# The input stage of a two-layer streaming encoder: other buffers, another order

## The chip, the cores and the metric

The kernel runs on one core of a Trainium2 chip. The metric is the device time of one execution in microseconds (us), the median of several; lower is better. All data is float32. Each product is made of three matmuls in fp32r, because both factors are split in a high part (a rounded copy) and a low part (what is left): high by high, high by low, low by high.

## The reference, cut to what matters

512 positions, 1024 features. Only the first mixer is touched by the change:

```
z = rms_norm(x) @ w_in                     # 1024 -> 4 x 512: a_x, a_g, b_u, b_v
a_x = causal_dwconv(a_x, conv_w, conv_b)   # 4 taps
r = sigmoid(a_x @ w_r + b_r); i = sigmoid(a_x @ w_i + b_i)
a = exp(-8 r softplus(-lam)); u = sqrt(1 - a*a) * (i * a_x)
h = scan(h = a*h + u over positions)
y_a = h * gelu(a_g)
v = layer_norm(gelu(b_v))                  # over the 512 features of each position
y_b = gelu(b_u) * (masked w_s over 128-position blocks applied to v, + b_s)
x = x + concat(y_a, y_b) @ w_out
```

Behind it come a gated MLP with a width-3 convolution, a chunked band attention, a second MLP and a last norm. They take the rest of the time and stay as they are.

## The kernel before, in words

Features lie on partitions: x is eight tiles of 128 features by 512 positions. A norm scales a tile by its gain on ScalarE (`norm_hi`, xh), VectorE makes the low part (`norm_lo`, xl, L722), squares and their sum (`norm_square` L436, `norm_add` L729) give 1/rms (`rstd`), which is multiplied in only after the projection.

Weights come in units of 128 by 1024. Every unit has four steps, each in its engine's order: the load into one of 6 raw buffers (SyncE, `load_unit`, waits for the low half of the unit 6 before), the high half on ScalarE (`split_hi`, L424, into one of 3 slots, waits until TensorE has used the unit 3 before), the low half on GpSimd (`split_lo`, L345 and L346, two instructions), and 24 matmuls on TensorE (`whole` or `tiles`, L1096 to L1098: 8 k tiles by 3 products). Semaphores w_hi, w_lo and w_used count units. All queues are written out by hand and run in order, so a unit's high half sits behind whatever ScalarE was given before it.

Units before: 0-3 a_x, 4-7 b_v, 8 gates (w_r, w_i), 9-12 b_u, 13 the first of a_g, 14 the spatial weights (w_s), 15-17 the rest of a_g, 18 on the output projection. PSUM has 8 banks of 128 by 512: MIX_BANKS take the projections in turn, and VectorE moves each out to SBUF times rstd (`scaled_out`, L788); SIDE_BANKS take gates, the transposes of b_v (L1195: layer norm wants positions on partitions) and the spatial products.

VectorE does the four taps in SBUF (L800 to L803), the low parts of the convolution result (`conv_lo`) and of half of v, layer norm (L837, L839), the scans (`recurrence`, L846 and L847), the sums with b_s (L875) and all products. `decay_rate` computes softplus(-lam) in small dependent steps between the sum of squares and the root. Scans 1 to 3 stand behind the spatial products, each followed by its gated product (L862). ScalarE does the gelus in SBUF, sigmoids, exp, tanh and roots, and loads a table when the function's set changes. The first table load stands behind the wait for the first weights. At the start ScalarE and VectorE take the x tiles with LAG = 5: from tile 5 on each tile's split is followed by the square and add of an earlier one. TensorE runs 14 warm-up matmuls, then unit 0 as the x tiles come, then unit 1. The output projection takes y tiles in the order 4-7 (y_b), then 0-3 (y_a), the first two units as the tiles come (`residual_start`); the y tiles' parts come from ScalarE (`split_y`, L534) and GpSimd (`y_split_lo`, L374), whose queues also hold the splits of units 17 to 21.

## Time and profile before

| | |
|---|---|
| median of 3 runs | 1139.53 us (1139.44 to 1141.24) |
| profiled execution: span of its instructions | 1138.7 us |
| TensorE busy | 1108.9 us, 97% |
| VectorE, ScalarE, GpSimd busy | 685.9, 430.3, 535.6 us |
| DMA | 115.08 MB, mean 101 GB/s |

All profile rows come from the one profiled execution; the profiler gives it no time outside the span, so its own time is the span, 0.8 us under the median. Starts are counted from the first instruction. A matmul's shown duration overlaps the next one's, so only start to start distances tell its cost. "Idle before" is followed by the releaser, the instruction whose end let this one go; "issue" means that the profile shows none.

### The profile page before, as it was taken

The page shows a single profiled execution, that of the slowest core. Times are in us where ns is not written, and L with a number is a line of the kernel's source. Part 1 is how long each engine was busy: PE and PEld are TensorE (multiplying, and loading weights), DVE is VectorE, ACT ScalarE, POOL GpSimd, SP SyncE. Part 2 cuts the span into 40 slices and gives each one's busy share as a digit, 9 for nine tenths or more (in the row PEclk, how much of TensorE's full clock was granted, in tenths as well). Part 3 has the DMA queues.
Part 4 walks back from the last instruction along what each step waited for, and adds up shares of the span by engine and source line. Part 5 has one row for each costly group of instructions (what it writes and reads, how often), then busy time and mean ns, then how long its engine had stood idle before and what let it go on. Part 6 is the DMA issues. An engine that isn't in the chain of part 4 may idle for free.

```text
span 1138.7 us, 15551 instructions
## 1 busy us (share of the span) xinstructions
PE 1108.9 (97%) x5215; PEld 922.4 (81%) x5215; DVE 685.9 (60%) x1081; ACT 430.3 (38%) x658; POOL 535.6 (47%) x411
## 2 busy tenths in 40 slices
PE   6999799999999999999999999999999999999996
PEld 4888688888888888888788888888888888888885
DVE  7969775766666652223777776675766666651113
ACT  5294244322223232332556555544232222333321
POOL 4447764544444445554332333264444444455552
PEclk8999899999999999999999999999999999999998
DMA  8282222322232223332322222132332223223302
GB/s 276 79 262 77 74 95 90 110 94 92 92 103 99 92 93 111 111 111 93 109 95 93 85 82 93 37 111 84 103 108 93 92 92 103 99 93 111 110 19 74
DMA packets 37588, 115.08 MB, mean 101 GB/s; under 512 B 4752, under 2 KB 7440, under 8 KB 37552
## 3 DMA queue, kind: packets, MB, share of 16 engines
q1 hardware_dynamic: 35376, 110.41, 29.3%
q10 hardware_dynamic: 2176, 4.19, 1.1%
q8 instruction: 23, 0.38, 0.1%
q14 instruction: 13, 0.11, 0.0%
HBM read 112.19 MB, written 6.59 MB: 104 GB/s over the span
## 4 chain that ended last, share of the span: by engine, by line
PE 34%; issue 31%; POOL 21%; DVE 2%; POOLq 0%; ACT 0%; DVEq 0%; ACTq 0%
POOL wl L346 12%; PE bank L1096 11%; PE bank L1097 11%; PE bank L1098 11%; POOL wl L345 10%; DVE rec L847 1%; DVE x L1089 0%; DVE rec L862 0%; DVE expm L846 0%; POOLq L343 0%; DVE axp L788 0%; PE bank L1281 0%; PE bank L1282 0%; PE bank L1328 0%; POOL yl L374 0%
## 5 line engine op out<-in xcount | busy, mean ns | idle before, releaser
L345 POOL TENSOR_TENSOR wl<-raw,wh 128x512 fp32r<-128x512 f32 x191 | 252.4, 1321 | 573.0 <-ACT wh L424 573.0
L1096 PE MATMUL bank<-xh,wh 128*128 128x512 f32 x1008 | 396.7, 394 | 7.8 <-DVE xl L722 7.8
L1098 PE MATMUL bank<-xh,wl 128*128 128x512 f32 x1008 | 393.4, 390 | 0.0
L1097 PE MATMUL bank<-xl,wh 128*128 128x512 f32 x1008 | 393.4, 390 | 0.0
L424 ACT ACTIVATE wh<-raw 128x1024 fp32r<-128x1024 f32 x191 | 202.2, 1060 | 359.7 <-PE bank L1098 317.2
L346 POOL TENSOR_TENSOR wl<-raw,wh 128x512 fp32r<-128x512 f32 x191 | 266.7, 1397 | 0.0
L1096 PEld LDWEIGHTS bank<-xh,wh 128*128 128x128 f32 x1008 | 189.9, 188 | 50.0 <-DVE xl L722 7.4
L1098 PEld LDWEIGHTS bank<-xh,wl 128*128 128x128 f32 x1008 | 189.7, 188 | 39.7
L1097 PEld LDWEIGHTS bank<-xl,wh 128*128 128x128 f32 x1008 | 189.9, 188 | 38.2
L1096 PE MATMUL bank<-ah,wh 128*128 128x512 f32 (+1 forms) x357 | 134.6, 377 | 0.0
L1097 PE MATMUL bank<-al,wh 128*128 128x512 f32 (+1 forms) x357 | 134.4, 377 | 0.0
L1098 PE MATMUL bank<-ah,wl 128*128 128x512 f32 (+1 forms) x357 | 134.4, 376 | 0.0
L958 DVE TENSOR_TENSOR x<-x,bank 128x512 f32 (+1 forms) x15 | 10.3, 687 | 155.6 <-PE bank L1282 155.6
L914 DVE TENSOR_TENSOR ub<-bank,rstd 128x512 f32<-128x512 f32 x86 | 59.4, 691 | 52.0 <-PE bank L1098 42.8
L918 DVE TENSOR_SCALAR bank<-ub,par 128x512 f32<-128x512 f32 x84 | 68.4, 814 | 17.2 <-DVE ub L914 17.2
L1096 PEld LDWEIGHTS bank<-ah,wh 128*128 128x128 f32 x357 | 67.2, 188 | 12.3
L1097 PEld LDWEIGHTS bank<-al,wh 128*128 128x128 f32 x357 | 67.2, 188 | 12.3
L1098 PEld LDWEIGHTS bank<-ah,wl 128*128 128x128 f32 x357 | 67.2, 188 | 12.3
L568 ACT ACTIVATE ah<-bank 128x512 f32 x42 | 25.2, 599 | 125.9 <-DVE bank L931 125.9
L919 DVE SCALAR_TENSOR_TENSOR bank<-ub,par,bank 128x512 f32<-128x512 f32 x84 | 63.4, 755 | 12.5 <-DVE bank L918 6.4
L920 DVE SCALAR_TENSOR_TENSOR bank<-ub,par,bank 128x512 f32<-128x512 f32 x84 | 63.4, 755 | 12.5 <-DVE bank L919 6.4
L729 DVE TENSOR_TENSOR acc<-acc,sq 128x512 f32<-128x512 f32 x39 | 53.4, 1370 | 7.8 <-ACT sq L436 7.3
(196 smaller groups left out, 1123.0 us busy)
## 6 DMA issues: line engine op xcount, KB each, us to landing
raw<-weights SPq DMA_DIRECT2D x191, 512.0 KB, 3.3
bias_scratch<-ext_scratch SPq DMA_DIRECT2D x1, 4096.0 KB, 19.1
bias<-bias_scratch ACTq DMA_DIRECT2D x8, 512.0 KB, 3.6
x<-x_in SPq DMA_DIRECT2D x8, 256.0 KB, 5.4
out<-x SPq DMA_DIRECT2D x4, 384.0 KB, 3.0
raw<-weights SPq DMA_DIRECT2D x2, 256.0 KB, 3.4
out<-x SPq DMA_DIRECT2D x2, 256.0 KB, 2.2
lng<-ln_g SPq DMA_DIRECT2D x1, 256.0 KB, 9.9
```

Of the source, the lines that this page charges most:

```text
L345: nc.gpsimd.tensor_tensor(low[:, 0:FIRST], raw[:, c % RAW, 0:FIRST], high[:, 0:FIRST], ALU.subtract)
L346: nc.gpsimd.tensor_tensor(low[:, FIRST:], raw[:, c % RAW, FIRST:], high[:, FIRST:], ALU.subtract).then_inc(w_lo, 1)
L424: nc.scalar.activation(wh[:, c % RING].rearrange("p k c -> p (k c)"), raw[:, c % RAW], ACT.Copy).then_inc(w_hi, 1)
L568: nc.scalar.activation(tile_of(ah, j + 3 * turn), bank[CONV_BANKS[1]][:].rearrange("p (a t) -> p a t", a=1), ACT.Copy).then_inc(act_hi[lay ...
L729: tt(acc[:], acc[:], sq[:, even], ALU.add).then_inc(x_acc, 1)
L914: tt(u[:, 2:], bank[UP_BANKS[t % 6]][:], rstd[:], ALU.mult).then_inc(up_free[layer], 1)
L918: link(ts(c[:], u[:, 2:2 + T], tap[2], tap[3], ALU.mult, ALU.add))
L919: link(stt(c[:], u[:, 1:1 + T], tap[1], c[:], ALU.mult, ALU.add))
L920: stt(c[:], u[:, 0:T], tap[0], c[:], ALU.mult, ALU.add).then_inc(conv_done[layer], 1)
L1096: nc.tensor.matmul(dst, w_hi_part, m_hi, start=first, stop=False)
L1097: nc.tensor.matmul(dst, w_hi_part, m_lo, start=False, stop=False)
L1098: return nc.tensor.matmul(dst, w_lo_part, m_hi, start=False, stop=last)
```

## The change

- Order and halves at the start: units 0 and 1 are both loaded and split in halves between the x tiles; TensorE takes k tiles of both in turns (FIRST_TILES). All x splits come first, then all squares, which ScalarE writes to PSUM banks and VectorE adds from there. Tables for Exp and Sqrt are pulled in by small activations; lam comes by a load of its own on ScalarE's queue.
- Convolution: VectorE scales into one of two buffers, ScalarE writes the first tap with the bias back to the PSUM bank, VectorE adds two taps in that bank and the last into SBUF. `conv_lo` moves to GpSimd. `decay_rate` moves behind the convolutions.
- b_v is projected with positions on partitions (x as the stationary factor, weights 512 wide, `v_tile`), so there are no transposes; its gelu takes rstd as a scale and stays in PSUM. Unit order: 0-3 a_x, 4, 5 b_v, 6 gates, 7, 8 b_v, 9-12 b_u, 13, 14 a_g, 15 spatial, 16, 17 a_g. The gates come among the b_v units.
- Decay: a second exp with twice the rate in place of the square of decay; roots, gelus of b_u and a_g in PSUM. The recurrences stand before the spatial products. All low parts of v are GpSimd's.
- Spatial products use three banks. The first output units use banks 6 and 2. The bias table's trip through DRAM comes behind two more units of weights.

```diff
...
-U_AX, U_BV, U_GATES, U_BU, U_AG0, U_SGU, U_AG1 = 0, 4, 8, 9, 13, 14, 15
+FIRST_TILES = [(0, 0), (0, 1), (1, 0), (0, 2), (1, 1), (0, 3), (1, 2), (0, 4), (1, 3), (0, 5), (0, 6), (0, 7),
+ (1, 4), (1, 5), (1, 6), (1, 7)]
+STAT_AT = 4
+U_AX, U_BU = 0, 9
+U_BV, U_GATES = [4, 5, 7, 8], 6
...
+BV_BANKS = [3, 4, 6, 7]
+SQUARE_BANKS = [3, 4, 5, 6]
+DECAY_BANKS = [0, 2, 1, 5]
+ROOT_BANKS = [2, 5]
+AG_BANKS = [3, 5, 0, 1]
+SGU_BANKS = [4, 6, 7]
+OUT_AHEAD = 2
...
+def load_half(c, half):
+  part = slice(FIRST * half, FIRST * half + FIRST)
+  sp.dma_start(raw[:, c, part], weights[c, :, part]).then_inc(raw_in[c] if half else half_in[c], 16)
+def load_x(m):
...
+load_half(0, 0)
+load_x(0)
+load_half(0, 1)
+load_x(1)
+load_half(1, 0)
+load_x(2)
+load_half(1, 1)
+for m in range(3, KT):
+  load_x(m)
...
+for c in range(RAW, 2 * RAW + 3):
...
+load_unit(2 * RAW + 3)
...
+for c in range(2 * RAW + 4, 3 * RAW):
...
+  nc.gpsimd.tensor_tensor(mxl[:, m], axc[:, m], mxh[:, m], ALU.subtract).then_inc(ax_lo, 1)
...
+split_lo(2)
...
+for c in range(3, 6):
+  split_lo(c)
+conv_lo(0)
+split_lo(6)
+for m in range(1, MT_A):
+  conv_lo(m)
+for c in range(7, 13):
+  split_lo(c)
+v_split_lo(0)
+split_lo(13)
+v_split_lo(1)
 pool.wait_ge(raw_in[U_SGU % RAW], 16 * (U_SGU // RAW + 1))
...
+pool.wait_ge(w_lo, 14)
+pool.wait_ge(v_lo, 2)
...
         0.0).then_inc(sgu_masked, 1)
 pool.wait_ge(sgu_masked, 1)
...
+split_lo(14)
+v_split_lo(2)
+v_split_lo(3)
 split_lo(U_SGU)
...
+split_lo(16)
 y_split_lo(0)
 y_split_lo(1)
...
+split_lo(17)
 y_split_lo(2)
 y_split_lo(3)
+split_lo(18)
+y_split_lo(4)
+y_split_lo(5)
+split_lo(19)
+y_split_lo(6)
+y_split_lo(7)
+split_lo(20)
 assert U_OUT == 3 * RAW
...
+for c in range(U_OUT + 3, 4 * RAW):
   split_lo(c)
 with pool.Fori(1, UNITS // RAW - 3) as turn:
   for c in range(3 * RAW, 4 * RAW):
...
+def preload(func, at=None):
+  nc.scalar.activation(idle2 if at is None else idle_mix[:, at:at + 1], idle, func)
+def half_hi_part(c):
+  act.wait_ge(half_in[c], 16)
+  nc.scalar.activation(wh[:, c].rearrange("p k c -> p (k c)")[:, 0:FIRST], raw[:, c, 0:FIRST],
+            ACT.Copy).then_inc(half_hi, 1)
+def other_half_hi(c):
+  act.wait_ge(raw_in[c], 16)
+  nc.scalar.activation(wh[:, c].rearrange("p k c -> p (k c)")[:, FIRST:], raw[:, c, FIRST:],
+            ACT.Copy).then_inc(w_hi, 1)
+def first_hi(m):
+  act.wait_ge(x_in_sem[m], 16)
+  norm_hi(0, m)
+act.dma_start(par[:, C_LRU:], params[:, C_LRU:]).then_inc(lru_in, 16)
...
+preload(ACT.Exp, 0)
+half_hi_part(0)
...
+first_hi(0)
...
+other_half_hi(0)
+preload(ACT.Sqrt, 1)
+first_hi(1)
+half_hi_part(1)
+first_hi(2)
+other_half_hi(1)
+for m in range(3, KT):
+  first_hi(m)
+split_hi(2)
+for m in range(KT):
+  if m >= 5:
+    act.wait_ge(x_acc, m - 3)
+  dst = bank[SQUARE_BANKS[(m - 1) % 4]] if m else acc
+  nc.scalar.activation(dst[:], x[:, m], ACT.Square).then_inc(x_sq, 1)
+split_hi(3)
+split_hi(4)
...
+def conv_tap(m):
+  act.wait_ge(ax_scaled, m + 1)
+  nc.scalar.activation(bank[MIX_BANKS[m]][:], axp[:, m % 2, 3:3 + T], ACT.Identity,
+            scale=lru_par(m, 3), bias=lru_par(m, 4)).then_inc(ax_tap, 1)
+def conv_hi(m):
...
+conv_tap(0)
+conv_tap(1)
+split_hi(5)
+conv_hi(0)
+conv_tap(2)
+conv_hi(1)
+conv_tap(3)
+split_hi(6)
+conv_hi(2)
+conv_hi(3)
+split_hi(7)
+def sigmoids(m):
+  for g in range(2):
+    item = 2 * m + g
+    if item < 2 * MT_A - 1:
+      act.wait_ge(gates_mm, item + 1)
+    else:
+      act.wait_ge(w_used, U_GATES + 1)
+    ps = bank[MIX_BANKS[item % 4]][:]
+    nc.scalar.activation(ps if g else rec[:, m], ps, ACT.Sigmoid,
+              bias=lru_par(m, 5 + g)).then_inc(gate_sig, 1)
+def tanh_rate(m):
+  act.wait_ge(gate_sig, 2 * m + 1)
+  nc.scalar.activation(expm[:, m], rec[:, m], ACT.Tanh, scale=lru_rate[:, m:m + 1]).then_inc(tanh_done, 1)
+preload(ACT.Sigmoid, 2)
+sigmoids(0)
+sigmoids(1)
+act.wait_ge(rate_done, 1)
+tanh_rate(0)
+tanh_rate(1)
+split_hi(8)
+sigmoids(2)
+sigmoids(3)
+tanh_rate(2)
+tanh_rate(3)
...
+  if m >= 2:
+    act.wait_ge(ix_done, m + 1)
+  nc.scalar.activation(bank[DECAY_BANKS[m]][:], rec[:, m], ACT.Exp, scale=lru_rate2[:, m:m + 1]
+            ).then_inc(decay2_done, 1)
+split_hi(9)
+for m in range(MT_A):
+  nc.scalar.activation(decay[:, m], rec[:, m], ACT.Exp, scale=lru_rate[:, m:m + 1]).then_inc(decay_done, 1)
+split_hi(10)
+preload(ACT.Gelu_apprx_tanh, 3)
+for n in range(4):
+  if n < 3:
+    act.wait_ge(bv_mm, n + 1)
...
+    act.wait_ge(w_used, U_BV[3] + 1)
+  ps = bank[BV_BANKS[n]][:]
+  nc.scalar.activation(ps, ps, ACT.Gelu_apprx_tanh, scale=rstd_col[:, n:n + 1]).then_inc(gelu_v, 1)
+split_hi(11)
+preload(ACT.Sqrt, 4)
...
+  if m == 0:
+    act.wait_ge(expm_done, MT_A)
+  if m >= 2:
+    act.wait_ge(u_done, m - 1)
+  nc.scalar.activation(bank[ROOT_BANKS[m % 2]][:], expm[:, m], ACT.Sqrt, scale=-1.0).then_inc(expm_root, 1)
+split_hi(12)
+def v_split_hi(n):
...
+def gelu_up(m):
+  act.wait_ge(bu_scaled, m + 1)
+  ps = bank[MIX_BANKS[m]][:]
+  nc.scalar.activation(ps if m < MT_A - 1 else gu[:], ps, ACT.Gelu_apprx_tanh).then_inc(gelu_u, 1)
...
+  act.wait_ge(ag_scaled, m + 1)
+  ps = bank[AG_BANKS[m]][:]
+  nc.scalar.activation(ps, ps, ACT.Gelu_apprx_tanh).then_inc(gelu_g, 1)
...
+v_split_hi(0)
+v_split_hi(1)
+split_hi(13)
+v_split_hi(2)
+v_split_hi(3)
+preload(ACT.Gelu_apprx_tanh, 5)
+gelu_up(0)
+gelu_up(1)
+split_hi(14)
+gelu_up(2)
+split_hi(U_SGU)
+gelu_up(3)
+gelu_gate(0)
+split_hi(16)
...
+split_hi(17)
+for s in range(2, 5):
+  split_y(s)
+gelu_gate(1)
+split_hi(18)
+split_y(5)
+gelu_gate(2)
+split_hi(19)
+split_y(6)
+gelu_gate(3)
+split_y(7)
+split_hi(20)
...
+  link(ts(lru_rate, lru_rate, -8.0, None, ALU.mult))
+  ts(lru_rate2, lru_rate, 2.0, None, ALU.mult).then_inc(rate_done, 1)
+for m in range(KT):
+  norm_lo(0, m)
+for m in range(1, KT):
+  dve.wait_ge(x_sq, m + 1)
+  if m > 1:
+    dve.wait_ge(x_acc, m)
+  tt(acc[:], acc[:], bank[SQUARE_BANKS[(m - 1) % 4]][:], ALU.add).then_inc(x_acc, 1 if m > 1 else 2)
+statistics(0)
...
+def conv_scale(m):
+  dve.wait_ge(w_used, U_AX + m + 1)
+  if m >= 2:
+    dve.wait_ge(ax_conv, m - 1)
+  tt(axp[:, m % 2, A_CONV - 1:], bank[MIX_BANKS[m]][:], rstd[:], ALU.mult).then_inc(ax_scaled, 1)
+def conv_taps(m):
+  ps, src = bank[MIX_BANKS[m]][:], axp[:, m % 2]
+  dve.wait_ge(ax_tap, m + 1)
+  link(stt(ps, src[:, 2:2 + T], lru_par(m, 2), ps, ALU.mult, ALU.add))
+  link(stt(ps, src[:, 1:1 + T], lru_par(m, 1), ps, ALU.mult, ALU.add))
+  stt(axc[:, m], src[:, 0:T], lru_par(m, 0), ps, ALU.mult, ALU.add).then_inc(ax_conv, 1)
+conv_scale(0)
+conv_scale(1)
+conv_taps(0)
+conv_scale(2)
+conv_taps(1)
+conv_scale(3)
+conv_taps(2)
+conv_taps(3)
...
+def gated_input(m):
+  dve.wait_ge(gate_sig, 2 * m + 2)
+  tt(axc[:, m], axc[:, m], bank[MIX_BANKS[(2 * m + 1) % 4]][:], ALU.mult).then_inc(ix_done, 1)
...
+  gated_input(m)
...
+  dve.wait_ge(tanh_done, m + 1)
+  dve.wait_ge(decay2_done, m + 1)
+  stt(expm[:, m], bank[DECAY_BANKS[m]][:], 1.0, expm[:, m], ALU.add, ALU.mult).then_inc(expm_done, 1)
...
+  dve.wait_ge(gelu_v, n + 1)
+  link(nc.vector.bn_stats(bn6[:, n], bank[BV_BANKS[n]][:]))
...
+def scan_input(m):
+  dve.wait_ge(expm_root, m + 1)
+  tt(axc[:, m], bank[ROOT_BANKS[m % 2]][:], axc[:, m], ALU.mult).then_inc(u_done, 1)
+def recurrence(m):
+  dve.wait_ge(decay_done, m + 1)
+  dve.wait_ge(u_done, m + 1)
+  link(nc.vector.tensor_tensor_scan(rec[:, m], decay[:, m], axc[:, m], 0.0, ALU.mult, ALU.add))
...
+for m in range(MT_A):
+  scan_input(m)
...
+  ps = bank[BV_BANKS[n]][:]
+  stt(ps, ps, ln_mv[:, n, 0:1], lng[:], ALU.subtract, ALU.mult).then_inc(ln_norm, 1)
...
+def scale_in_place(unit, b, done):
+  dve.wait_ge(w_used, unit + 1)
+  tt(bank[b][:], bank[b][:], rstd[:], ALU.mult).then_inc(done, 1)
+scale_in_place(U_BU, MIX_BANKS[0], bu_scaled)
+scale_in_place(U_BU + 1, MIX_BANKS[1], bu_scaled)
...
+scale_in_place(U_BU + 2, MIX_BANKS[2], bu_scaled)
+recurrence(1)
+recurrence(2)
+scale_in_place(U_BU + 3, MIX_BANKS[3], bu_scaled)
+recurrence(3)
+scale_in_place(U_AG[0], AG_BANKS[0], ag_scaled)
...
+  tt(rec[:, m], rec[:, m], bank[AG_BANKS[m]][:], ALU.mult).then_inc(y_prod, 1)
...
+    ps = bank[SGU_BANKS[item % 3]][:].rearrange("p (n g i) -> p n g i", n=2, g=2)
...
+  tt(vg[:, gp], vg[:, gp], bank[MIX_BANKS[gp]][:] if gp < MT_A - 1 else gu[:], ALU.mult).then_inc(y_prod, 1)
...
+  scale_in_place(U_AG[m], AG_BANKS[m], ag_scaled)
...
+for unit, k in FIRST_TILES:
+  if k == 0:
+    pe.wait_ge(half_lo, unit + 1)
...
+    pe.wait_ge(w_lo, unit + 1)
...
+  ins = tiles(bank[MIX_BANKS[unit]][:], unit, [k], k == 0, k == KT - 1, (xh, xl))
+  if k == KT - 1:
+    ins.then_inc(w_used, 1)
+pe.wait_ge(w_lo, U_AX + 3)
+tiles(bank[MIX_BANKS[2]][:], U_AX + 2, range(STAT_AT), True, False, (xh, xl))
...
+tiles(bank[MIX_BANKS[2]][:], U_AX + 2, range(STAT_AT, KT), False, True, (xh, xl)).then_inc(w_used, 1)
...
+whole(U_AX + 3, MIX_BANKS[3])
+def v_tile(u, a):
+  unit, k = U_BV[u], 2 * u + a
+  slot = unit % RING
+  if a == 0:
+    pe.wait_ge(w_lo, unit + 1)
+  wide = [w[:, slot, 4 * a:4 * a + 4].rearrange("p k c -> p (k c)") for w in (wh, wl)]
+  for n in range(4):
+    ins = product(bank[BV_BANKS[n]][:], xh[:, k, P * n:P * n + P], xl[:, k, P * n:P * n + P], *wide,
+           k == 0, k == KT - 1)
+    if k == KT - 1 and n < 3:
+      ins.then_inc(bv_mm, 1)
+  if a == 1:
+    ins.then_inc(w_used, 1)
+def gate_items(ms):
+  slot = U_GATES % RING
+  for m in ms:
+    pe.wait_ge(ax_lo, m + 1)
+    for g in range(2):
+      item = 2 * m + g
+      if item < 4:
+        pe.wait_ge(ax_conv, item + 1)
+      else:
+        if g:
+          pe.wait_ge(ix_done, m - 1)
+        else:
+          pe.wait_ge(gate_sig, 2 * (m - 2) + 1)
+      k = g * MT_A + m
+      ins = product(bank[MIX_BANKS[item % 4]][:], wh[:, slot, k], wl[:, slot, k],
+             mxh[:, m], mxl[:, m], True, True)
+      ins.then_inc(w_used if item == 2 * MT_A - 1 else gates_mm, 1)
+pe.wait_ge(rstd_done, 1)
+v_tile(0, 0)
+v_tile(0, 1)
+v_tile(1, 0)
...
+gate_items([0, 1])
+v_tile(1, 1)
+gate_items([2, 3])
+for u in range(2, 4):
+  v_tile(u, 0)
+  v_tile(u, 1)
+pe.wait_ge(expm_done, 1)
+whole(U_BU, MIX_BANKS[0])
+pe.wait_ge(expm_done, 3)
+whole(U_BU + 1, MIX_BANKS[1])
+pe.wait_ge(u_done, 3)
+whole(U_BU + 2, MIX_BANKS[2])
+pe.wait_ge(u_done, 4)
+whole(U_BU + 3, MIX_BANKS[3])
+pe.wait_ge(ln_affine, 1)
+whole(U_AG[0], AG_BANKS[0])
+def mix_items(items):
+  slot = U_SGU % RING
+  for item in items:
+    gp, half = item // 2, item % 2
+    if item < 2:
+      pe.wait_ge(v_lo, 2 * half + 2)
+    if item < 3:
+      pe.wait_ge(ln_affine, item + 2)
+    else:
+      pe.wait_ge(sgu_free, item - 2)
+    for n in range(2):
+      ins = product(bank[SGU_BANKS[item % 3]][:, 256 * n:256 * n + 256],
+             mxh[:, 2 * half + n, P * gp:P * gp + P], mxl[:, 2 * half + n, P * gp:P * gp + P],
+             wh[:, slot, 2 * gp:2 * gp + 2].rearrange("p a b -> p (a b)"),
+             wl[:, slot, 2 * gp:2 * gp + 2].rearrange("p a b -> p (a b)"), True, True)
+    ins.then_inc(w_used if item == GROUPS - 1 else sgu_mm, 1)
...
+mix_items(range(3))
+pe.wait_ge(gelu_u, 4)
+tiles(bank[AG_BANKS[1]][:], U_AG[1], range(4), True, False, (xh, xl))
+mix_items(range(3, 6))
+tiles(bank[AG_BANKS[1]][:], U_AG[1], range(4, KT), False, True, (xh, xl)).then_inc(w_used, 1)
+mix_items(range(6, GROUPS))
+pe.wait_ge(y_prod, 1)
+whole(U_AG[2], AG_BANKS[2])
+pe.wait_ge(y_prod, 2)
+whole(U_AG[3], AG_BANKS[3])
...
+  for b in range(OUT_AHEAD):
...
+      if b == 0:
+        ready(n)
...
+  for b in range(OUT_AHEAD):
...
+residual_rest(U_OUT, 0, (yh, yl), OUT_AHEAD)
...
+  a_x, a_g, b_u = (zin[MT_A * q:MT_A * q + MT_A] for q in range(3))
...
+  b_v = w_in[:, 3 * D_A:].reshape(KT // 2, 2, P, D_A).transpose(0, 2, 1, 3)
+  parts = [a_x, b_v[0:2], gates, b_v[2:], b_u, a_g[0:2], sgu, a_g[2:], column_tiles(w_out)]
...
```

## Rows read from the trace of the kernel before

**Rows 1.** Page, the span in 40 equal slices: TensorE's busy tenths, and its granted clock.

```profile
PE   6999799999999999999999999999999999999996
...
PEclk8999899999999999999999999999999999999998
```

**Rows 2.** Windows: start:end length, busy us (count) of PE, PEld, DVE, ACT, POOL, clock, DMA.

```profile
8.06:28.42 20.36, 14.28 (x49) 10.54 (x49) 18.08 (x25) 13.32 (x20) 10.48 (x8) 0.83 0.88 301
...
32.20:62.95 30.75, 30.75 (x138) 25.43 (x137) 26.12 (x29) 11.26 (x14) 16.39 (x12) 1.00 0.37 122
...
120.40:142.47 22.07, 15.59 (x49) 11.91 (x48) 14.02 (x10) 6.04 (x10) 15.32 (x10) 0.77 0.22 72
...
142.47:175.73 33.26, 33.16 (x146) 27.15 (x145) 23.56 (x21) 15.24 (x21) 20.91 (x14) 1.00 0.29 95
...
19.75:24.61 4.86, 4.86 (x11) 3.80 (x12) 4.25 (x8) 2.55 (x5) 0.29 (x1) 0.50 1.06 317
...
125.24:130.50 5.26, 5.26 (x13) 4.11 (x13) 5.14 (x4) 2.09 (x3) 4.07 (x3) 0.50 0.33 100
```

**Rows 3.** Timeline of TensorE: start us, us, line, out<-in, count, idle before and releaser.

```profile
16.38 0.50 PE L1096 MATMUL bank<-xh,wh 128*128 128x512 f32 x1 [3.00 <-DVE xl L722]
...
19.75 0.80 PE L1096 MATMUL bank<-xh,wh 128*128 128x512 f32 x1 [2.40 <-DVE xl L722]
...
28.42 0.95 PE L1135 MATMUL bank<-small,acc 128*128 128x1 f32 x8
...
70.44 1.91 PE L1195 MATMUL bank<-ident,vg 128*128 128x128 f32 x16
...
72.10 0.48 PE L1096 MATMUL bank<-xh,wh 128*128 128x512 f32 x1
...
125.24 0.77 PE L1096 MATMUL bank<-yh,wh 128*128 128x512 f32 x1 [4.45 <-issue]
...
134.18 0.80 PE L1096 MATMUL bank<-yh,wh 128*128 128x512 f32 x1 [2.03 <-POOL yl L374]
```

**Rows 4.** Timeline of GpSimd (POOL), 110 to 125 us.

```profile
111.89 1.29 POOL L345 TENSOR_TENSOR wl<-raw,wh 128x512 fp32r<-128x512 f32 x1
...
114.85 3.91 POOL L374 TENSOR_TENSOR yl<-vg,yh 128x512 fp32r<-128x512 f32 x2
...
122.96 2.18 POOL L346 TENSOR_TENSOR wl<-raw,wh 128x512 fp32r<-128x512 f32 x1
```

**Rows 5.** Timeline of VectorE (DVE), 114 to 119 us.

```profile
115.47 2.20 DVE L847 TENSOR_TENSOR_SCAN rec<-decay,expm 128x512 f32<-128x512 f32 x1
```

**Rows 6.** Groups by form, VectorE, whole span: busy us, mean ns, idle before.

```profile
L919 DVE SCALAR_TENSOR_TENSOR bank<-ub,par,bank 128x512 f32<-128x512 f32 x84 | 63.4, 755 | 12.5 <-DVE bank L918 6.4
...
L847 DVE TENSOR_TENSOR_SCAN rec<-decay,expm 128x512 f32<-128x512 f32 x4 | 8.7, 2185 | 0.1
...
L846 DVE TENSOR_TENSOR expm<-expm,axc 128x512 f32<-128x512 f32 x4 | 6.4, 1592 | 0.1
...
L788 DVE TENSOR_TENSOR axp<-bank,rstd 128x512 f32<-128x512 f32 x8 | 5.5, 687 | 1.8 <-issue 1.6
```

**Rows 7.** Groups by form, ScalarE (ACT), 0 to 200 us.

```profile
L424 ACT ACTIVATE wh<-raw 128x1024 fp32r<-128x1024 f32 x32 | 33.5, 1051 | 23.6 <-PE bank L1098 23.0 <-DMA raw<-weights 0.6
...
L497 ACT ACTIVATE expm<-bank,par 128x512 f32<-128x512 f32 x4 | 2.8, 704 | 0.0
...
L512 ACT ACTIVATE expm<-expm 128x512 f32<-128x512 f32 x4 | 2.3, 620 | 0.7 <-DVE expm L827 0.7
```

**Rows 8.** Timeline of ScalarE, at the start and at 90 to 95 us.

```profile
4.09 1.28 ACT L462 ACT_TABLE_LOAD   x1 [4.09 <-DMA raw<-weights]
...
7.47 3.63 ACT L428 ACTIVATE xh<-x,par 128x512 fp32r<-128x512 f32 x5 [0.32 <-DMA x<-x_in]
...
92.86 1.28 ACT L457 ACT_TABLE_LOAD   x1
...
94.16 0.20 ACT L457 ACTIVATE small<-small 128x1 f32<-128x1 f32 x1
```

289 lines of the change are left out of this document (39 added, 250 removed).

## The prediction

> **What bounds the kernel now.** I read the page first, then windows of the input stage, then the timelines of its engines. TensorE is busy nearly everywhere; the only slices below nine tenths are the first and the fifth of forty, and both are also where the granted clock sags [rows 1]. So the kernel is bound by TensorE, and all that a change of the input stage can do is to take out time in which it idles or runs at the lower clock there.
>
> At full clock a 512-column matmul follows the one before in 30.75/135 = 0.2278 us (135 starts lie in that stretch; the row's count has three that only reach into it) [rows 2]. I call 24 of them, one unit, 5.47 us. The stretch from the first real matmul, 8.06, to 28.42 holds two units, 10.93 us of work, in 20.36: 9.4 us lost. The stretch from 120.40 to 142.47 holds 48 starts, 10.93 us, in 22.07: 11.1 us lost [rows 2]. The timeline says how: waits for xl of 3.0 and 2.4 us and the clock at 1.2 GHz for 4.86 us after them; then a wait of 4.45 us before the output projection, another of 2.03, each followed by a stretch at 1.2 GHz [rows 2, 3]. The 4.45 us wait is put down to "issue", but GpSimd finishes the low half of the first output unit at 122.96 + 2.18 = 125.14 (wl L346) and TensorE starts at 125.24: it waited for that weight half [rows 3, 4]. Everything after 175.73 is untouched, except that it starts earlier [rows 2].
>
> **Durations.** VectorE with a PSUM operand takes 0.69 us (TENSOR_TENSOR) or 0.75 (SCALAR_TENSOR_TENSOR) whatever GpSimd does; with two SBUF operands it takes up to 1.6, and the scan 2.19, where GpSimd is at work [rows 6]. Likewise a GpSimd subtraction takes 1.29 alone and 1.7 to 2.2 beside them [rows 4]. The ends fit one operation at a time: the scan runs from 115.47 to 117.67, the next GpSimd end is 114.85 + 3.91 = 118.76, 1.09 later [rows 4, 5]. From such pairs I estimate that a GpSimd half holds the port 1.25 us and a scan 1.08; they add up when both are due. ScalarE: 1.05 for the high half of a unit, about 0.6 from one activation to the next, 1.28 for a table and 0.2 for the small activation that pulls it in [rows 7, 8]. Small dependent VectorE steps are 0.2 us apart, also an estimate (their groups have 0.16 to 0.18 each).
>
> **Start.** The first table load now lies in idle time, where it stood between the landing and the first split, 4.09 to 5.37 [rows 8]. The weights are there at 4.09 (that is what ended ScalarE's wait), so the first high half (0.63 us for 512 columns) ends at 4.7, its low half on GpSimd (1.29) at 6.0; x tile 0's high half (0.72) runs about 5.1 to 5.8, its low half (0.75, held up to 6.05 by GpSimd) ends at 6.85. First matmul 7.0 instead of 8.06: 1.1 us gained. But unit 0's second half (to 6.7) and a Sqrt table load (1.5 with its activation) are now queued on ScalarE ahead of x tile 1: its high half starts at 8.15 (7.47 before [rows 8]), its low half ends at 9.7, so TensorE idles 2.0 us after its first k tile. Unit 1 is needed third, and its first low half is ready at 10.9 (high to 9.4, GpSimd behind xl 1 from 9.65), 0.6 us idle; xl of tile 3 costs 0.3 more. The other tiles are ahead: all eight VectorE splits come without adds between them (before, 1.7 us each with an add after each), the last ends near 16, and the sixteen k tiles taken in turns are bound by TensorE. Idle 2.9 us. The total of bytes loaded up to x tile 7 is the same, so its landing doesn't move; tiles 3 to 5 land up to 1 us later and aren't the last thing waited for. Clock: before, it fell after two waits with 0.7 us of work between. Here stand waits of 2.0 and 0.6 us with one k tile of 0.7 between. At least nothing is lost, at most what 4.86 us at half rate cost, 2.4 [rows 2]; I take 1.6, nearer to the upper end, since the engine is idle here for most of the stretch from 7.7 to 11. So 4.5 lost instead of 9.4: 4.9 gained, 6.0 with the earlier start; units 0 and 1 end at 7.0 + 10.93 + 4.5, 22.5 rounded, instead of 28.4. Half a unit, statistics (0.8, by the small matmuls at 28.42 [rows 3]), half a unit, spreading 0.8 and the copy on ScalarE 0.7 give rstd at 30.5; unit 3 ends at 22.5 + 10.93 + 1.6 = 35.0, 35.2 with the starts of each group. The squares and sums moved behind (8 x 0.6 on ScalarE, adds with a PSUM operand 0.77 apart) end at 22, before statistics is due at 25.2: hidden. The seventeen dependent steps of decay_rate go from between sums and root to behind the convolutions, where they end at 46.6, before the first tanh is due at 48.4: hidden.
>
> **Middle.** The sixteen transposes go, 1.7 us (70.44 to 72.10, where the next matmul starts) [rows 3]. The v_tile products are as many, with as many columns, as the units that they replace: 0. Convolution: 4 scales of 0.7 and 12 steps of 0.79 (0.75 and a link), no port conflict: from rstd at 30.5 to 43.1. TensorE meanwhile does units 2 and 3 and the first three v_tiles to 43.4, so the gates don't wait. Later it reaches unit 9 at 62.5 with the low half ready at 61.5, units 11 and 12 with the roots done about 1 us ahead: hidden, but with 1 us of cover each.
>
> **The new wait.** Before the spatial products TensorE needs unit 15's low half. The chain on ScalarE and VectorE, in queue order: conv end 43.1; high half and unit 7: 44.7; Sigmoid table 1.4: 46.1; 4 sigmoids, 2 tanh, unit 8: 50.7; 4 and 2 again: 54.2; Exp table 1.3 and 4: 57.9; unit 9, 4 exps, unit 10: 62.4; Gelu table and 4 gelus: 66.2; unit 11: 67.2; Sqrt table and root: 68.8; Newton steps 1.1 and 4 scan inputs 2.7: 72.7; layer norm 8 x 0.73: 78.6; high half of v3 0.65, Gelu table 1.4, 2 gelus 1.1, unit 14 1.05: 82.9. Then GpSimd has six halves, two of unit 14, v2, v3, two of unit 15, 7.5 us, and three scans cut in, 3.2: 93.6. TensorE is done with unit 13 at 35.2 + 10 units of 5.47 = 89.8. It waits 3.8 us. After the 4.45 us wait of before, 13 matmuls ran at 1.2 GHz in 5.26 us [rows 2, 3], 13 x 0.1992 = 2.6 lost; I take that again. Cost 6.4.
>
> **Tail.** From 93.6 TensorE has the spatial products and three units, 22.3 us, and 2.6 for the slow stretch: 118.5. The low half of the first output unit then hangs on a high half that waits only for the end of the spatial products, and is there at about 115. The recurrences are done by 90, so a gated product has a scale, a gelu, a product and two splits before it; the seventh y tile is there at 121, asked for at 122.6. The 11.1 us go, with 1.5 us of cover.
>
> Sum: 6.0 + 1.7 + 11.1 - 6.4 = 12.4. From the profiled span of 1138.7 that is 1126.3; the median shown, 1139.53, lies 0.8 above that span, and I forecast against it: 1127.1.
>
> **Bounds of what no row shows.** ScalarE writing to PSUM: the nearest rows are PSUM to SBUF, 0.70 with a bias operand, and SBUF to SBUF, 0.62 [rows 7]; VectorE's steps with source and target in PSUM take 0.755, no more than one pass [rows 6]. Lower end 0.6, upper end twice that, if reading and writing take turns; I take 0.62, the nearest rows. A scan without GpSimd beside it: 1.1 to 2.2; I take 1.2 where GpSimd idles, 0.5 us at most on the way.
>
> **Rivals.** A: GpSimd keeps up. If the scans don't conflict (3.2) or v3's chain is 4 us shorter than I add up, nothing is lost before unit 15: 1127.1 - 6.4 = 1120.7. For it: 3.8 us in a chain of 50 us is 8%. Against: six GpSimd operations behind one high half are there by order.
> B: no gain at the start, because splits of ScalarE and a table load starve TensorE as xl did: 1127.1 + 6.0 = 1133.1. For it: tile 1 is later than before. Against: the adds are gone from between.
> C: slower than before. Activations that write PSUM take 1.2 instead of 0.6. Eight squares, 4 taps, 4 sigmoids, 4 exps, 4 roots, 11 gelus: the squares delay statistics by 1.6, a tap costs 0.6, 18 activations ahead of unit 15 delay its chain by 10.8, the gelus on the way to y add 1.5, and two more waits bring a fall of the clock of 2.6 each: 19.7, and 1127.1 + 19.7 = 1146.8. It decides from 12.4 of these 19.7, about 0.98 us for one. Nothing in the trace speaks for it.
> D: each table switch stops ScalarE for a second time as long as the load. Five switches lie on the chain to unit 15, 5 x 1.28 = 6.4 later: 1127.1 + 6.4 = 1133.5. Against: a load starts at 92.86 for 1.28 and the next activation at 94.16, nothing between [rows 8]. The Trainium skill (ScalarE: Activation LUTs, What ACT_TABLE_LOAD costs) has such a rule: a DRAIN of 1.38 us joins each switch. By its figure the five would make 6.9 us and 1134.0; the trace does not agree with it.
> E: the change doesn't do what it says, the last wait before the output projection stays since GpSimd's queue is still last: 11.1 less than forecast, 1138.2, same as before within 0.2%. By my sum the half is there at 115 for use at 118.5.
>
> **Chances.** Forecast 0.53, A 0.21, B 0.11, C 0.07, D 0.05, E 0.03. Likeliest case alone: 1123 to 1131 (slow clock at the start 0 to 2.4, the wait 3.8 +- 3). The range reaches 1.7 beyond A (the clock staying up at the start, 1.6, with A) and to B and D: 1119 to 1134; C, E and the far edges of the others are outside, under 0.2. What this measurement can tell from no change is 0.2%, 2.3 us. Faster 0.9 (forecast, A, B, D), same 0.03, slower 0.07.
>
> **What would show it.** First real matmul at 7.0, first two units done at 21 to 23; no transposes; a wait of TensorE of 2 to 6 us before the first 256-column product, ended by wl from GpSimd, and 1.2 GHz behind it; no wait over 1 us at the first yh matmul; end of the output projection at 163 instead of 175.7. Wrong would be: a wait at units 9 to 12, activations into PSUM at 1 us or more, or the clock low over more than two stretches.

## The result, and the profile after

The changed kernel takes 1135.76 us (median of 10 runs, 1132.89 to 1137.83), the kernel before 1139.86 us (10 runs, 1138.29 to 1141.24). The ratio is 0.9963, 95% interval 0.9954 to 0.9972: 0.4% faster, by 4.1 us and not by the 12.4 forecast, and 1.8 us outside the predicted range. The span of the profiled execution is 1133.6 us (1135.43 us as timed), 5.1 less than before. The experiments below ran on several chips, on which the kernel before took 1138.8 to 1139.9 us, so medians of different experiments compare to about 1 us; each ratio is to the kernel before on the same chip.

The page of the kernel after: totals, then the span in 40 slices.

```profile
PE 1111.0 (98%) x5199; PEld 917.3 (81%) x5199; DVE 651.4 (57%) x1062; ACT 435.8 (38%) x672; POOL 534.8 (47%) x417
...
PE   8998999999999999999999999999999999999996
...
PEclk9999999999999999999999999999999999999998
```

Both weak slices of [rows 1] are better: the first rose from 6 to 8 tenths, the fifth from 7 to 9. The fourth, where the new wait lies, fell from 9 to 8. The clock is at nine tenths everywhere but in the last slice, which shows 8 as before. But TensorE is busy 2.1 us longer than before (1111.0 against 1108.9), though it has 16 transposes less to do. That is the first sign of what went wrong: time was taken out at the start and put back elsewhere.

Windows of the kernel after, columns as in [rows 2]. In order: gates to unit 9; the wait and the spatial products; the output projection; the stretch up to the first MLP's down projection; that down projection; attention and the second up projection; second down projection.

```profile
42.37:63.99 21.62, 19.55 (x86) 15.68 (x85) 12.93 (x27) 18.52 (x28) 10.91 (x9) 1.00 0.23 76
90.97:118.28 27.31, 24.12 (x123) 20.83 (x121) 14.37 (x26) 9.67 (x14) 18.94 (x15) 0.94 0.23 77
118.28:163.07 44.79, 44.79 (x193) 35.99 (x192) 25.30 (x23) 17.52 (x24) 28.73 (x21) 1.00 0.30 99
163.07:398.91 235.84, 235.84 (x1049) 195.48 (x1048) 160.00 (x221) 72.98 (x92) 109.62 (x86) 1.00 0.29 96
398.91:520.01 121.10, 121.10 (x520) 97.28 (x519) 30.98 (x29) 35.20 (x40) 64.22 (x48) 1.00 0.31 103
520.01:997.38 477.37, 474.94 (x2347) 395.14 (x2345) 328.51 (x619) 200.90 (x361) 195.86 (x151) 1.00 0.28 92
997.38:1119.99 122.61, 122.61 (x597) 101.73 (x596) 24.73 (x32) 35.18 (x43) 61.92 (x47) 1.00 0.22 73
```

The last four of these stages in the kernel before:

```profile
175.73:411.58 235.85, 235.85 (x1050) 195.48 (x1048) 159.99 (x221) 72.99 (x92) 109.61 (x86) 1.00 0.29 96
411.58:529.22 117.64, 117.64 (x521) 97.41 (x519) 30.89 (x29) 35.19 (x40) 63.96 (x48) 1.00 0.32 106
529.22:1005.12 475.90, 473.36 (x2346) 395.13 (x2345) 328.48 (x619) 200.78 (x361) 196.04 (x151) 1.00 0.28 92
1005.12:1125.05 119.93, 119.93 (x598) 102.19 (x596) 24.71 (x32) 35.18 (x43) 61.81 (x47) 1.00 0.22 75
```

The output projection ends at 163.07, where it ended at 175.73 [rows 2]: 12.66 us gained, against 12.4 forecast (partly by luck, as shown below). The next stretch takes the same time in both, 235.84 and 235.85 us. The three late stages behind it take 3.46, 1.47 and 2.68 us more, 7.6 together, and 12.66 - 7.6 is the 5.1 that the spans differ by. No instruction of these stages was changed. The profile shows no idle time of TensorE in either down projection (busy time and length agree), and the clock is full. The first of them has 519 start to start distances in both kernels: 117.64/519 = 0.2267 us from one matmul to the next became 121.10/519 = 0.2333. It is the pace of the matmuls that is slower, and it is even: over the 121 us no start lies more than 0.01 us off a straight line of 0.2333 us a step, while ScalarE works for 35 us of them, GpSimd for 64 and the DMA engines for a third. Contention with another engine or with a transfer would come and go with its work, so it isn't that.

The waits of TensorE in the kernel after, 7 to 175 us: line waited for, us in total, times, longest.

```profile
PE bank L1223 <- POOL wl L371: 3.2, 1, 3.2
PE bank L1223 <- DVE xl L843: 2.3, 2, 1.7
PE bank L1223 <- DVE axc L933: 2.1, 1, 2.1
PE bank L1223 <- POOL wl L383: 0.2, 1, 0.2
```

And the timeline of TensorE at these waits (start, duration, idle before and releaser):

```profile
7.79 0.47 PE L1223 MATMUL bank<-xh,wh 128*128 128x512 f32 x1 [0.62 <-DVE xl L843]
...
10.44 0.50 PE L1223 MATMUL bank<-xh,wh 128*128 128x512 f32 x1 [1.71 <-DVE xl L843]
...
48.39 0.40 PE L1225 MATMUL bank<-mxh,wl 128*128 128x512 f32 x1
50.86 0.50 PE L1223 MATMUL bank<-mxh,wh 128*128 128x512 f32 x1 [2.08 <-DVE axc L933]
...
90.97 0.39 PE L1225 MATMUL bank<-xh,wl 128*128 128x512 f32 x1
94.55 0.39 PE L1223 MATMUL bank<-wh,mxh 128*128 128x256 f32 x1 [3.19 <-POOL wl L371]
...
118.28 0.40 PE L1223 MATMUL bank<-yh,wh 128*128 128x512 f32 x1
```

Three of the four were forecast: the start, and the new wait before the spatial products, ended by GpSimd's low half of unit 15. The wait at 50.86 for `gated_input` (L933) was not. The 4.45 us wait before the first yh matmul [rows 3] is gone: no releaser stands behind 118.28.

### The profile page after: what moved, and what is told of

The parts are those of the page before. It is cut to its first block, busy times and chain, and to the rows that moved or that the text cites. A ratio compares the mean times of both kernels' runs of the same rounds, so it can differ in the third digit from the quotient of the medians.

```text
span 1133.6 us, 15509 instructions
## 1 busy us (share of the span) xinstructions
PE 1111.0 (98%) x5199; PEld 917.3 (81%) x5199; DVE 651.4 (57%) x1062; ACT 435.8 (38%) x672; POOL 534.8 (47%) x417
## 4 chain that ended last, share of the span: by engine, by line
PE 38%; issue 32%; POOL 23%; DVE 3%; ACT 2%; DMA 0%; POOLq 0%; DVEq 0%; SPq 0%; ACTq 0%
PE bank L1223 13%; PE bank L1225 13%; PE bank L1224 12%; POOL wl L371 12%; POOL wl L370 10%; ACT wh L466 1%; POOL mxl L395 0%; DVE x L1216 0%; DMA x<-x_in 0%; ACT L499 0%; DVE bank L917 0%; DVE axc L918 0%; DVE bank L916 0%; POOLq L368 0%; ACT decay L597 0%
## 5 line engine op out<-in xcount | busy, mean ns | idle before, releaser
L370 POOL TENSOR_TENSOR wl<-raw,wh 128x512 fp32r<-128x512 f32 x190 | 249.1, 1311 | 565.3 <-ACT wh L466 565.3
L1223 PE MATMUL bank<-xh,wh 128*128 128x512 f32 x976 | 383.3, 393 | 2.5 <-DVE xl L843 2.3
L1225 PE MATMUL bank<-xh,wl 128*128 128x512 f32 x976 | 380.3, 390 | 0.0
L1224 PE MATMUL bank<-xl,wh 128*128 128x512 f32 x976 | 379.9, 389 | 0.0
L371 POOL TENSOR_TENSOR wl<-raw,wh 128x512 fp32r<-128x512 f32 x190 | 259.0, 1363 | 0.0
L1223 PEld LDWEIGHTS bank<-xh,wh 128*128 128x128 f32 x976 | 183.4, 188 | 42.6 <-DVE xl L843 2.5
L1225 PEld LDWEIGHTS bank<-xh,wl 128*128 128x128 f32 x976 | 183.2, 188 | 38.8
L1224 PEld LDWEIGHTS bank<-xl,wh 128*128 128x128 f32 x976 | 183.4, 188 | 36.9
L1224 PEld LDWEIGHTS bank<-al,wh 128*128 128x128 f32 x357 | 66.9, 188 | 14.5
L1223 PEld LDWEIGHTS bank<-ah,wh 128*128 128x128 f32 x357 | 66.9, 188 | 14.5
L1225 PEld LDWEIGHTS bank<-ah,wl 128*128 128x128 f32 x357 | 66.9, 187 | 14.5
L843 DVE SCALAR_TENSOR_TENSOR xl<-x,par,xh 128x512 fp32r<-128x512 f32 (+1 forms) x32 | 37.7, 1191 | 31.0 <-ACT xh L470 31.0
```

The source lines that it names most:

```text
L370: nc.gpsimd.tensor_tensor(low[:, 0:FIRST], raw[:, c % RAW, 0:FIRST], high[:, 0:FIRST], ALU.subtract)
L371: nc.gpsimd.tensor_tensor(low[:, FIRST:], raw[:, c % RAW, FIRST:], high[:, FIRST:], ALU.subtract).then_inc(w_lo, 1)
L843: stt(tile_of(xl, m), tile_of(x, m), gain(norm, m), tile_of(xh, m), ALU.mult, ALU.subtract).then_inc(x_lo, 1)
L1223: nc.tensor.matmul(dst, w_hi_part, m_hi, start=first, stop=False)
L1224: nc.tensor.matmul(dst, w_hi_part, m_lo, start=False, stop=False)
L1225: return nc.tensor.matmul(dst, w_lo_part, m_hi, start=False, stop=last)
```

## A hypothesis from the diff

What did the change do to late matmuls? One line of the full diff reaches them without touching an instruction:

```diff
-small = persistent("small", [P, 62], F32)
+small = persistent("small", [P, 72], F32)
```

`small` lies in SBUF ahead of everything but x, xh, xl, the raw weights, wh, wl and a few small tiles. Starts are rounded to 32 bytes, so all that is allocated behind it (yh, yl, mxh, mxl; in later stages ah, al, oh, ol in the same memory) moved by 32 bytes. In bytes within a partition, with the distance to wh modulo 256:

```
              xh      wh      ah/yh/oh   xh to wh   ah to wh
before        32896   90240   125568     0          0
after         32896   90240   125600     0          32
```

Matmuls that stream xh or xl keep their pace in the kernel after (0.2267, and the 235.84 us above); those that stream ah and al, yh and yl, oh and ol don't. The steps inside the tiles (2048 bytes for a k tile, 512 for a block of weights) are multiples of 256, so the distance holds for each matmul of a stage. Theory: the pace of a 512-column matmul depends on how streamed and stationary tile lie to each other in SBUF.

## Experiments on the addresses

Of each kernel one window stands here, its first down projection, from the start of its first matmul to the start of its last, 519 distances; columns as above. Ratios are to the kernel before.

**E1**, the kernel after with `small` of 80 columns, 64 bytes from the place before.

```diff
-small = persistent("small", [P, 72], F32)
+small = persistent("small", [P, 80], F32)
```

> The changed kernel with one number changed: the tile small has 80 columns in place of 72, so every tile allocated behind it starts at a multiple of 64 bytes, as before the change, and not at one of 64 plus 32. Theory (place): matmuls that stream yh, mxh, ah or oh follow each other in 0.2267 us again, not 0.2333; about 1390 full-width ones, so 9 us less: a median near 1126.5, ratio to the kernel before about 0.988. Rival (time given back by the later stages, since the earlier weights or the bias table come at another moment): no difference, about 1135.8, and the later steps stay at 0.2333.

Measured: 1129.43 us, ratio 0.9916 (0.9902 to 0.9929).

```profile
399.74:518.55 118.81, 118.81 (x521) 97.47 (x519) 30.97 (x29) 35.19 (x40) 64.23 (x48) 1.00 0.31 105
```

8 more columns that nobody reads make the kernel 6.3 us faster by the medians, 5.4 by the two ratios. So the address matters. But 118.81/519 = 0.2289 is not 0.2267: 64 bytes are better than 32, not as good as none. "Aligned to 64 bytes is enough" is thereby wrong.

**E2**, the kernel before with `small` of 72 columns and nothing else.

```diff
-small = persistent("small", [P, 62], F32)
+small = persistent("small", [P, 72], F32)
```

> The kernel before with small 72 columns wide and nothing else. Place: steps of 0.2333 us for yh, mxh, ah, oh, about 1390 x 0.0066 = 9 us slower, near 1149, ratio 1.008. Rival (a consequence of the new input stage): 1139.9, no difference.

Measured: 1147.14 us, ratio 1.0067 (1.0053 to 1.0081).

```profile
411.45:532.55 121.10, 121.10 (x520) 97.27 (x519) 30.99 (x29) 35.20 (x40) 64.30 (x48) 1.00 0.31 103
```

The same 121.10 us as in the kernel after, in a kernel whose input stage is the old one. This line of the diff by itself costs 7 to 8 us; no contention from the new order is needed to explain it.

**E3 and E4** ask which address counts. E3 is the kernel before with 32 bytes ahead of wh and 32 behind wl: ah is then 32 bytes further from wh, xh 32 bytes nearer to it (modulo 256 that is 32 and 224). E4 puts 32 bytes ahead of xh and 32 behind xl: xh is again 32 nearer to the weights, ah at distance 0 with both of them at other addresses.

```diff
+pad0 = persistent("pad0", [P, 8], F32)
 wh, wl = ...          # E3; in E4 the two lines are xh and xl
+pad1 = persistent("pad1", [P, 8], F32)
```

> The kernel before with 32 bytes put in ahead of wh and again behind wl, so that only the two weight tiles, which nearly all matmuls hold still in the array, start at 64 plus 32. If the place of the streamed operand alone counts: 1139.9, steps of 0.2277 as before (only 48 narrow matmuls stream wh or wl). If the place of any operand counts: over 2900 + 1070 full-width matmuls x 0.0066, some 26 to 30 us slower.

> The kernel before with 32 bytes ahead of xh and again behind xl, so that only the streamed tiles of all projections from x are shifted. Place of the streamed operand: 3024 matmuls x 0.0066 = 20 us slower, near 1160, steps of 0.233 where xh or xl is streamed and 0.2267 for ah. Rival (only tiles beyond some address, or ah alone, are touched): no difference.

Measured: E3 1165.42 us, ratio 1.0235 (1.0218 to 1.0252); E4 1156.06 us, ratio 1.0153 (1.0136 to 1.0171). Windows of the first up projection (200 to 300 us, streams xh and xl) and the first down projection; E3, then E4, then the first of the kernel before.

```profile
200.00:300.00 100.00, 100.00 (x430) 80.51 (x429) 69.29 (x94) 28.86 (x36) 47.95 (x38) 1.00 0.28 95
419.02:540.12 121.10, 121.10 (x520) 97.28 (x519) 30.92 (x29) 35.25 (x40) 64.05 (x48) 1.00 0.30 103
```

```profile
200.00:300.00 100.00, 100.00 (x430) 80.51 (x429) 68.16 (x93) 28.36 (x36) 46.67 (x37) 1.00 0.28 95
417.73:535.40 117.67, 117.67 (x521) 97.41 (x520) 30.92 (x29) 35.20 (x40) 63.98 (x48) 1.00 0.31 106
```

```profile
200.00:300.00 100.00, 100.00 (x443) 82.81 (x442) 70.59 (x96) 30.06 (x38) 48.30 (x40) 1.00 0.30 100
```

In 100 us the window counts 430 matmuls instead of 443, 0.2333 us a step instead of 0.2267, where xh is 32 off the weights, whichever of the two was moved. And ah starts at the same address, 125632, in E1, E3 and E4, whose wh starts at 90240, 90272 and 90304: the stage takes 118.81, 121.10 and 117.67 us. The streamed tile's address alone is thus ruled out; the distances are 64, 32 and 0.

**E7** moves all by 32 bytes (the pad stands ahead of x), and keeps each distance.

```diff
+pad0 = persistent("pad0", [P, 8], F32)
 x = ...
```

> The kernel before with 32 bytes ahead of its first tile, x: every tile starts at 64 plus 32, and no distance between two of them changes. Distance theory: no difference, 1139 and steps of 0.2267 for ah, 0.2277 for xh. Rival (a tile must itself start at a multiple of 64): every full-width matmul 0.0066 us slower, over 1165.

Measured: 1138.97 us, ratio 0.9998 (0.9989 to 1.0008): the same.

```profile
410.68:528.32 117.64, 117.64 (x521) 97.44 (x519) 30.92 (x29) 35.20 (x40) 63.93 (x48) 1.00 0.30 106
```

ah starts here where it did in E2 (125600) and wh where it did in E3 (90272), both of them slow. So no absolute alignment is at work; the distance is.

**E5 and E6** give the kernel after distances of 256 and of 128 bytes.

```diff
-small = persistent("small", [P, 72], F32)
+small = persistent("small", [P, 128], F32)    # E5;  E6: [P, 96]
```

> The changed kernel with small 128 columns wide: yh, mxh, ah and oh then start as far from wh, counted modulo 256 bytes, as in the kernel before (distance 0). The first aligned version stood at distance 64 and left about half of its ah steps at 0.229 to 0.232 us. Theory (what counts is the distance between the two operands that TensorE reads): all ah steps at 0.2267, and 1117 x 0.0022 = 2.5 us plus some for yh and oh less than that version: 1126, ratio 0.9885. Rival (a multiple of 64 is enough and the mixed steps have another cause): 1129.4 again.

> The same with 96 columns, a distance of 128 bytes. If the distance counts modulo 128: 1126, steps of 0.2267. If modulo 256: between that and 1135.8, with steps over 0.2267.

Measured: E5 1126.01 us, ratio 0.9884 (0.9867 to 0.9901); E6 1136.18 us, ratio 0.9964 (0.9950 to 0.9978). E5, three late stages; E6, the first:

```profile
397.18:514.82 117.64, 117.64 (x521) 97.41 (x519) 30.91 (x29) 35.20 (x40) 63.96 (x48) 1.00 0.31 106
514.82:990.72 475.90, 473.36 (x2347) 395.18 (x2345) 328.53 (x619) 200.89 (x361) 196.06 (x151) 1.00 0.27 92
990.72:1110.64 119.92, 119.92 (x597) 102.21 (x596) 24.72 (x32) 35.18 (x43) 61.80 (x47) 1.00 0.22 75
```

```profile
399.48:520.58 121.10, 121.10 (x521) 97.41 (x520) 30.97 (x29) 35.20 (x40) 64.27 (x48) 1.00 0.30 103
```

With 256 bytes all three stages have the lengths of the kernel before, to 0.01 us. With 128 the stage is as slow as with 32, though 128 is the rounder number. Together: 0 and 256 give 0.2267 us, 64 gives 0.2289, 32 and 128 give 0.2333. E5 is what the prediction had in mind, the new input stage in front of an untouched rest: it forecast 1127.1, and this kernel takes 1126.0 (how much of that is luck stands below).

Why the chip does so stays open. The step from 0.2267 to 0.2333 us is 16 cycles at 2.4 GHz, an estimate from the two paces. The weights of later matmuls are loaded while matmuls run (PEld is busy for 97 of the 121 us); that these two reads meet is a guess that fits a cost depending on their distance, but no run here separates them. The Trainium skill (SBUF — State Buffer, Who interferes with whom) gives TensorE two independent read ports, one for the moving operand and one for weight loads, and lets only VectorE and GpSimd contend. By that rule E1 to E7 would all show 0.2267; the trace does not agree with it.

## Experiments on the two waits

With the pace restored, what remained were the waits behind 48.39 (2.08 us idle in the kernel after, 2.47 start to start) and behind 90.97 (3.19 idle, 3.58 start to start). Of each start to start distance 0.23 us is the matmul's own. The first came from `decay_rate`, which the prediction had called hidden. The timeline of VectorE in the kernel after, at its small steps:

```profile
41.71 1.31 DVE L883 TENSOR_SCALAR small<-small 128x4 f32<-128x4 f32 x1
43.06 0.18 DVE L884 RECIPROCAL small<-small 128x4 f32<-128x4 f32 x1
43.27 1.00 DVE L885 TENSOR_TENSOR small<-small 128x4 f32<-128x4 f32 x1
44.31 1.21 DVE L886 TENSOR_TENSOR small<-small 128x4 f32<-128x4 f32 x1
45.55 1.23 DVE L887 TENSOR_SCALAR small<-small 128x4 f32<-128x4 f32 x1
46.81 2.40 DVE L889 SCALAR_TENSOR_TENSOR small<-small 128x4 f32<-128x4 f32 x7
...
50.13 1.27 DVE L933 TENSOR_TENSOR axc<-axc,bank 128x512 f32<-128x512 f32 x2
```

GpSimd beside it, in the same kernel:

```profile
41.70 3.80 POOL L391 TENSOR_TENSOR mxl<-axc,mxh 128x512 fp32r<-128x512 f32 x3
45.45 1.30 POOL L370 TENSOR_TENSOR wl<-raw,wh 128x512 fp32r<-128x512 f32 x1
```

Four columns take 0.17 us where GpSimd is idle (E8 below). But the first step ends at 43.02, just behind GpSimd's first of three subtractions (a third of the 3.80 us is 1.27, and 41.70 + 1.27 = 42.97); the third at 44.27, behind the second one (44.2); the next two at 45.52 and 46.78, behind those that end at 45.50 and 46.75. So even a step of four columns waits until GpSimd's instruction is over, and while VectorE does its 0.2 us, GpSimd starts the next. Only RECIPROCAL passed freely. The Trainium skill (SBUF — State Buffer, SBUF: two separate sides) tells of such a lock, held for a whole instruction, for VectorE operations with two SBUF inputs or in a mode that takes two ports; the trace agrees for the TENSOR_TENSOR steps at 1.00 and 1.21 and the free RECIPROCAL at 0.18.

**E8** takes both waits on: `decay_rate()` before the wait for the first statistics, where VectorE idles, and unit 14's high half ahead of the Gelu table's load.

```diff
 # VectorE, in statistics(0), ahead of its wait
+decay_rate()
 # ScalarE
+split_hi(14)
 preload(ACT.Gelu_apprx_tanh, 5)
 ...
-split_hi(14)
```

(`small` has 128 columns in E8 to E11.)

> The changed kernel with small at 128 columns, decay_rate moved ahead of the wait for rstd, and unit 14's high half moved ahead of the Gelu table on ScalarE. Theory: decay_rate's small steps took up to 1.3 us each beside GpSimd and held back the gates (wait of 2.2 us at 48.4), unit 14's high half held back GpSimd's six halves (wait of 3.4 us at 91). Both waits go or fall under 1 us, and the slow clock behind them: 4 to 7 us under the version with distance 0 alone, about 1121. Rival (TensorE waits next for something that is as late): under 2 us gained.

Measured: 1125.83 us, ratio 0.9884 (0.9865 to 0.9903), no different from E5: the rival, not the theory. The small steps in their new place, in E8:

```profile
27.65 0.17 DVE L885 TENSOR_SCALAR small<-small 128x4 f32<-128x4 f32 x1
...
30.86 0.17 DVE L896 TENSOR_SCALAR small<-small 128x4 f32<-128x4 f32 x1
```

The seventeen take 3.4 us (27.65 to 31.03) instead of 8.5 (41.71 to 50.22), and the waits of TensorE between 7 and 175 us in E8 no longer have one for L933's result:

```profile
PE bank L1224 <- POOL wl L371: 3.1, 1, 3.1
...
```

But the one before the spatial products grew back: E5 had 2.6 us among the gates (and 1.2 GHz behind it) and 2.12 here; E8 has nothing there and 3.46 here, start to start. GpSimd's timeline in E8 tells why:

```profile
83.28 1.42 POOL L370 TENSOR_TENSOR wl<-raw,wh 128x512 fp32r<-128x512 f32 x1
...
86.83 3.44 POOL L395 TENSOR_TENSOR mxl<-vg,mxh 128x512 fp32r<-128x512 f32 x2
90.23 1.26 POOL L370 TENSOR_TENSOR wl<-raw,wh 128x512 fp32r<-128x512 f32 x1
91.46 1.26 POOL L371 TENSOR_TENSOR wl<-raw,wh 128x512 fp32r<-128x512 f32 x1
```

Unit 14's high half was ready at 80.65, 2.6 us before GpSimd took it; an earlier high half buys nothing when the queue behind it is full. Unit 15's low half ends at 92.7, and TensorE starts at 92.77.

**E9** has only the first of the two edits.

> The kernel after with `small` at 128 columns (distance 0, as in e5) and one further edit: decay_rate() is done by VectorE ahead of its wait for the first unit's statistics, not behind it; unit 14's high half stays where the change put it. E8 had this edit and a second one together. If the gates' wait (2.60 us in e5, 2.24 in the kernel after) is on the path, unit 9 begins about 4 us earlier than the 66.47 of e5, at 62 to 63, and the time is some 2 to 4 us under e5's 1126.0, at 1122 to 1124. If GpSimd's low halves set the end of the stage, as e8's 1125.8 lets one think, the four microseconds come back as a longer wait before the spatial products (3.5 us and more, not 2.12), the output units start within a microsecond of e5's 117.8, and the time is 1125.0 to 1126.5.

Measured: 1124.92 us, ratio 0.9874 (0.9857 to 0.9890). Unit 9 starts at 62.55, 3.9 us before E5's 66.47, and TensorE then stands 3.49 us at 89.52; the output units start at 116.55 against 117.81. The first theory's 1122 to 1124 is missed; the second, with 1125.0 as its lower end and a start within 1 us, is missed by 0.1 and 0.3 us. Of four microseconds at most one is left, 1.1 by the medians, and the intervals of E5 and E9 overlap. E9 is no slower than E8 and waits as long before the spatial products, so the move of unit 14's high half shows no gain.

**E10** is E8 with four subtractions moved off GpSimd. VectorE's fourth scaling also moves, ahead of the third scan.

```diff
 # GpSimd: the four v_split_lo go.   VectorE, ahead of its scans:
+v_split_lo(0)
+v_split_lo(1)
 scale_in_place(U_BU, MIX_BANKS[0], bu_scaled)
 scale_in_place(U_BU + 1, MIX_BANKS[1], bu_scaled)
+v_split_lo(2)
+v_split_lo(3)
 recurrence(0)
 ...
 recurrence(1)
+scale_in_place(U_BU + 3, MIX_BANKS[3], bu_scaled)
 recurrence(2)
-scale_in_place(U_BU + 3, MIX_BANKS[3], bu_scaled)
```

> E8's kernel (both waits' edits, `small` at 128 columns) with the four low halves of v's gated tiles taken from GpSimd to VectorE, which does them ahead of its first scans; GpSimd then goes from unit 14's low half straight to unit 15's. In e8 GpSimd spent 2.21, 2.21, 2.21 and 1.27 us on the four, the last two (3.5 us) between units 14 and 15, and unit 15's low half ended at 92.7, when TensorE had stood since 89.3. Theory: GpSimd's queue sets the start of the spatial products. Then the wait of 3.47 us is gone or under 1 us, the output units start 2.5 to 4 us before e8's 116.55, and the time is 1121.5 to 1123.5. Rival: VectorE's scans and scalings, 2.8 us later by the four subtractions, hold what follows (gated products, output units), and the time stays at 1125 to 1126 with the idle time moved to between 94 and 118.

Measured: 1124.75 us, ratio 0.9876 (0.9860 to 0.9893). The wait stayed, 3.37 us start to start behind 89.29. The theory missed; the rival was right that VectorE's longer queue takes the gain back, but it put the idle time between 94 and 118, where there is none. GpSimd in E10, then ScalarE:

```profile
89.20 1.27 POOL L370 TENSOR_TENSOR wl<-raw,wh 128x512 fp32r<-128x512 f32 x1 [4.08 <-ACT wh L458]
```

```profile
87.58 0.58 ACT L620 ACTIVATE bank<-bank 128x512 f32<-128x512 f32 x1 [4.37 <-DVE bank L974]
88.07 1.05 ACT L458 ACTIVATE wh<-raw 128x1024 fp32r<-128x1024 f32 x1
```

GpSimd now idles 4.08 us for unit 15's high half, which stands on ScalarE behind the third gelu, which waits for VectorE's scaling, which stands behind the subtractions and a scan. What left the one queue came back through the other two.

**E11** undoes that knot: two moves on top of E10.

```diff
 # ScalarE
 gelu_up(1)
+split_hi(U_SGU)
 gelu_up(2)
-split_hi(U_SGU)
 # VectorE: the third scaling ahead of recurrence(0)
```

> E10's kernel with two moves: ScalarE takes unit 15's high half after the second gelu of the up branch, not after the third (which in e10 started only at 87.58, behind VectorE's scaling of its tile), and VectorE scales the third tile ahead of its first scan. In e10 GpSimd stood 4.08 us for that high half and unit 15's low half ended at 92.6. Theory (GpSimd is no longer what sets this stage, ScalarE's queue order is): the high half runs at 84.3 to 85.4, as soon as its place in the ring is free, the low half ends at 88 to 89.5, TensorE, done with unit 13 at 89.3, waits under 0.5 us, the output units start at 113 to 114 and the time is 1121 to 1122.5. Rival, that something behind holds TensorE in its place (the gelus of the up branch ahead of unit 14's product, or the spatial sums by VectorE): the wait of 3.37 us breaks up into waits between 89 and 114 of the same sum, and the time stays at 1124 to 1125.

Measured: 1120.99 us (1120.54 to 1123.28), ratio 0.9851 (0.9838 to 0.9865). ScalarE in E11, GpSimd, then TensorE:

```profile
84.27 1.06 ACT L458 ACTIVATE wh<-raw 128x1024 fp32r<-128x1024 f32 x1 [1.19 <-PE bank L1226]
```

```profile
86.67 2.21 POOL L371 TENSOR_TENSOR wl<-raw,wh 128x512 fp32r<-128x512 f32 x1
```

```profile
89.21 0.39 PE L1226 MATMUL bank<-xh,wl 128*128 128x512 f32 x1
89.43 0.28 PE L1224 MATMUL bank<-wh,mxh 128*128 128x256 f32 x1
```

The high half runs at 84.27, when its slot is free (its releaser is TensorE), the low half ends at 88.88, and TensorE goes from 89.21 to 89.43 without a wait. One wait is left behind it, 0.6 us at 97.11 for VectorE's sums. The output units start at 113.01, 3.4 us before E10's 116.45. This kernel beats both: 17.8 us under the kernel before, and 14.8 under the kernel after by the medians (12.8 by the ratios).

## Why the prediction was wrong, and where it was right

**The step that failed** is "Everything after 175.73 is untouched, except that it starts earlier", and with it the one pace at full clock, 0.2278 us, for every 512-column matmul. The edit of `small` has no term in the sum; it has no instruction either. Its bill: 3.46 + 1.47 + 2.68 us in the late stages, and 1.2 in the output projection (118.28 to 163.07, 44.8 us for 192 matmuls at distance 32; 113.01 to 156.61, 43.6, in E11 at distance 0), 8.8 in all. E5 against the kernel after says 9.8 by the medians, 9.0 by the ratios. That is about the 8.7 by which the forecast of 1127.1 missed. No rival had it; B and D came near the measured time by another route, and neither happened.

**Right.** The 11.1 us of the tail went: no wait over 1 us at the first yh matmul, and the projection starts at 118.28 (forecast 118.5) and ends at 163.07 (163). The transposes are gone. The start: the last matmul of units 0 and 1 and half of unit 2 starts at 23.95, statistics begin at 24.18 (forecast 25.2), so rival B falls. The new wait has the place and the releaser that were forecast, 3.58 us start to start or 3.35 beyond the matmul's own 0.23, against 3.8. Rival A (GpSimd keeps up) did not happen for the reason given against it. Rival C falls: activations from PSUM to PSUM take 0.57 to 0.66 us in the groups of the kernel after, those from SBUF to PSUM 0.58 to 0.78 (the taps), under the 0.98 from which it would decide. Rival D falls: the table load at 43.43 takes 1.28, and the next activation comes at 44.73.

**Right in kind, wrong in size.** First matmul at 7.79 (forecast 7.0; 6.88 to 7.56 in the experiments with this start), waits of 2.11 and 0.58 us start to start (2.0 and 0.6 idle were forecast), but no fall of the clock behind them, where 1.6 us was put. That was luck of the profiled execution. From 11.5 to 14.5 us the granted clock was 1.00 in the kernel after, E10 and E11, and 0.50 to 0.65 in E1, E5, E6, E8 and E9, whose first wait was as long (2.1) or, in E5 and E6, longer (2.55 and 2.3). In E8 that lost 1.4 us (7 distances in 2.99 us instead of 1.59), and these five began statistics at 24.81 to 25.17. The slow stretch behind the spatial wait cost 1.46 (18 narrow matmuls in 3.61 us at a granted clock of 0.57, 2.15 in E11 without a wait), not 2.6. Forecast and measured part of the sum there: 6.4 and 4.8.

**Luck.** The projection starts at 118.28 and ends at 163.07 because errors cancel. Statistics come 1.0 us early and unit 9 comes 1.5 late; the wait and the slow stretch then cost 1.6 less than forecast, and the end at 163.07 contains 1.2 us of the addresses' bill. E5's 1126.0 is near the forecast in the same way: unit 9 starts at 66.47, 4.0 us late, and the wait before the spatial products costs 1.9 beyond the matmul's own time at full clock (1.00 behind it), where 6.4 was put.

Two slips of the arithmetic changed little: 4 x 0.7 + 12 x 0.79 behind 30.5 is 42.8 and not 43.1, and the 5.26 us at 1.2 GHz hold 12 starts (the row's 13 has one that only reaches in), 2.5 us lost and not 2.6.

**Wrong and nearly free of effect.** "They end at 46.6: hidden" for `decay_rate`: they ended at 50.22 and TensorE waited 2.24 us beyond its matmul's own 0.23, so unit 9 began at 63.99, not 62.5. The prediction knew that VectorE operations on SBUF stretch beside GpSimd [rows 6], and priced those of 512 columns so, but not those of 4. E9 shows how little it was worth with the next wait behind it, 1.1 us at most.

## What to carry to other kernels

Before calling a stage untouched, list the addresses of its operands: an edit of a buffer's size moves all that is allocated behind it, and a matmul-bound stage can run 3% slower without one changed instruction; compare start to start distances of the same matmul before looking for waits. Padding so that streamed and stationary tiles lie a multiple of 256 bytes apart was worth 9 to 10 us here, more than the 4.1 that the rewrite had kept without it. With queues in fixed order, removing a wait pays only when each queue that feeds the next one is checked: E8, E9 and E10 took out a holdup each and won 0.2 to 1.3 us on E5, no more than their intervals leave open; E11 moved two instructions and won 3.8 on E10 by the medians, 2.8 by the ratios, 3.4 at the start of the output units.

## What the hardware showed that was not expected

- A 512-column fp32r matmul at full clock follows the one before in 0.2267 us when streamed and stationary tile lie at a multiple of 256 bytes from each other; 64 bytes off that it takes 0.2289, and 32 or 128 bytes off 0.2333. Moving both together changes nothing (E7). Other distances were not measured, apart from 32 bytes the other way (0.2333).
- A VectorE step on 4 columns takes 1.0 to 1.3 us beside a GpSimd subtraction, as it ends only behind that instruction's end; alone it takes 0.17. A RECIPROCAL on 4 columns took 0.18 beside one.
- The same first wait of 2.1 us, start to start, was followed by 1.2 GHz in three executions (E1, E8, E9) and by 2.4 GHz in three others (the kernel after, E10, E11).
